# Recurrence of the first mixer: one VectorE operation per state update, from two neighbouring PSUM banks

**Profiler page.** How to read it: one execution, slowest core, us unless ns; L and a number is a source line. 1 busy time by engine, 2 the same in 40 slices (tenths; PEclk the granted TensorE clock), 3 DMA queues, 4 the chain that set the end, 5 groups by cost and what they waited for, 6 DMA issues and landing times.

```text
span 3666.1 us, 54610 instructions
## 1 busy us (share of the span) xinstructions
PE 3512.9 (96%) x21508; PEld 2919.6 (80%) x21508; DVE 1976.5 (54%) x2724; ACT 1468.1 (40%) x2204; POOL 21.4 (1%) x38
## 2 busy tenths in 40 slices
PE   8999996799999999999999999999999999999998
PEld 7888765578887888898678888778888897788887
DVE  4442479854434443335754424765777357567753
ACT  3332432243323332334643324654544247454432
POOL 0000000000000000000000000000000000000000
PEclk9999996699999999999999999999999999999999
DMA  3223220022232223222022233012333330222332
GB/s 128 96 95 98 78 71 9 2 81 97 97 92 85 94 96 96 82 92 81 9 85 96 94 97 95 28 38 90 98 97 96 96 102 13 64 87 95 96 96 91
DMA packets 84098, 296.08 MB, mean 81 GB/s; under 512 B 9504, under 2 KB 9504, under 8 KB 83680
## 3 DMA queue, kind: packets, MB, share of 16 engines
q1 hardware_dynamic: 82512, 288.24, 24.8%
q0 software_dynamic: 1424, 5.51, 0.5%
HBM read 291.61 MB, written 2.10 MB: 80 GB/s over the span
## 4 chain that ended last, share of the span: by engine, by line
PE 88%; DVE 7%; ACT 2%; issue 2%; DMA 1%; SPq 0%; DVEq 0%; ACTq 0%
PE PS L255 23%; PE PS L246 22%; PE PS L247 22%; PE PS L352 2%; PE PS L355 2%; PE PS L353 2%; PE PS L1011 2%; PE PS L1022 1%; PE PS L1035 1%; PE PS L386 1%; DVE WK L2565 1%; DVE H_LO L479 1%; ACT WHI L218 1%; DVE WLO L222 1%; PE PS L393 1%
## 5 line engine op out<-in xcount | busy, mean ns | idle before, releaser
L246 PE MATMUL PS<-WK_R,WHI 128*128 128x512 f32 (+1 forms) x3712 | 1443.2, 389 | 14.9 <-DVE WLO L222 7.9
L247 PE MATMUL PS<-WK_R,WLO 128*128 128x512 f32 (+1 forms) x3712 | 1437.5, 388 | 0.0
L222 DVE TENSOR_TENSOR WLO<-RAW,WHI 128x1024 fp32r<-128x1024 f32 x563 | 689.0, 1224 | 1196.2 <-ACT WHI L218 1193.6
L218 ACT ACTIVATE WHI<-RAW 128x1024 fp32r<-128x1024 f32 x563 | 596.4, 1059 | 1005.9 <-PE PS L255 827.3
L246 PEld LDWEIGHTS PS<-WK_R,WHI 128*128 128x128 f32 x3712 | 698.5, 188 | 167.7 <-issue 23.3
L247 PEld LDWEIGHTS PS<-WK_R,WLO 128*128 128x128 f32 x3712 | 698.5, 188 | 142.2 <-issue 0.7
L255 PE MATMUL PS<-H_LO,WHI 128*128 128x512 f32 x2680 | 671.4, 391 | 3.9 <-DVE H_LO L479 3.8
L255 PEld LDWEIGHTS PS<-H_LO,WHI 128*128 128x128 f32 x2680 | 502.1, 188 | 115.9 <-DVE H_LO L479 13.1
L255 PE MATMUL PS<-HID_LO,WHI 128*128 128x512 f32 x1056 | 263.2, 389 | 0.0
L255 PEld LDWEIGHTS PS<-HID_LO,WHI 128*128 128x128 f32 x1056 | 197.9, 188 | 40.9
L1203 DVE SCALAR_TENSOR_TENSOR SC<-SC,VEC 128x511 f32<-128x511 f32 x176 | 132.2, 751 | 110.4 <-ACT SC L1170 98.5
(11 more groups left out here) (377 smaller groups left out, 3478.2 us busy)
## 6 DMA issues: line engine op xcount, KB each, us to landing
RAW<-in_ffn_gu SPq DMA_DIRECT2D x176, 512.0 KB, 3.4
RAW<-in_f_up SPq DMA_DIRECT2D x88, 512.0 KB, 3.6
RAW<-in_ffn_dn SPq DMA_DIRECT2D x64, 512.0 KB, 3.5
RAW<-in_c_in SPq DMA_DIRECT2D x32, 512.0 KB, 3.5
RAW<-in_f_dn SPq DMA_DIRECT2D x32, 512.0 KB, 3.5
RAW<-in_ffn_dn SPq DMA_DIRECT2D x32, 384.0 KB, 3.2
RAW<-in_a_in SPq DMA_DIRECT2D x22, 512.0 KB, 3.5
RAW<-in_b_out SPq DMA_DIRECT2D x16, 512.0 KB, 3.5
```

Source lines behind the costliest of these rows:

```text
L218: nc.scalar.activation(WHI[:, slot, :], RAW[:, slot, :], ACT.Copy).then_inc(S("w_hi"), 1)
L222: nc.vector.tensor_tensor(WLO[:, slot, :], RAW[:, slot, :], WHI[:, slot, :].bitcast(F32), ALU.subtract).then_inc(S("w_lo"), 1)
L246: pe.matmul(o, WHI[:, slot, w], hi(k), start=(first and b_ == 0), stop=False)
L247: pe.matmul(o, WLO[:, slot, w], hi(k), start=False, stop=False)
```

**Old kernel.**

| | before |
|---|---|
| time, median of 3 runs | 3669.43 us (3666.24 to 3671.0) |
| the profiled execution's own time | 3667.91 us |
| its span in the trace | 3666.1 us |
| TensorE busy | 3512.9 us (96%) |
| VectorE busy | 1976.5 us (54%) |
| ScalarE busy | 1468.1 us (40%) |
| mean granted TensorE clock | 0.978 of full |

**Reference program.**

```python
def rwkv7_scan(r, w, k, v, kk, a):          # (B, T, H, N), H = 8 heads, N = 64
    def step(state, inp):
        r_t, w_t, k_t, v_t, kk_t, a_t = inp
        s_kk = jnp.einsum('bhvk,bhk->bhv', state, kk_t)
        state = (state * w_t[:, :, None, :]
                 - s_kk[..., None] * (kk_t * a_t)[:, :, None, :]
                 + v_t[..., None] * k_t[:, :, None, :])
        y_t = jnp.einsum('bhvk,bhk->bhv', state, r_t)
        return state, y_t
    ...

def mixer_ab(h, ...):
    proj = h @ w_in
    ...
    y = rwkv7_scan(rh, hs(decay), kh, vh, kk, hs(a))
    ...                                      # norm per head, bonus, gate: y_a
    conv = lax.conv_general_dilated(glu, ...)  # 31 taps over 512 features
    y_b = jax.nn.silu(layer_norm(conv, ...))
    return jnp.concatenate([y_a, y_b], axis=-1) @ w_out
```

**Change tried.** The products of the state, `F2 x state`, are laid into PSUM by pair of heads and not by half of the partitions: pairs 0 and 2 into one bank, pairs 1 and 3 into the other, 128 columns each, on all 128 partitions. One VectorE addition reads both banks by one access pattern and writes the whole next state; it signals once where two additions signalled twice. For each of the two pairs of banks the distance between them is one access pattern's step (0 and 1; 3 and 4). The products come in the order that the output products had. Banks 1, 4 and 5 change places in `BA`, `BB`, the transpositions and the fourth `gram`.

```diff
-    BA, BB = [0, 4, 3, 5], [6, 7, 1, 2]
+    BA, BB = [0, 1, 3, 4], [6, 7, 5, 2]
+    PAIRED = ((0, 0), (1, 1), (0, 2), (1, 3), (1, 0), (0, 1), (1, 2), (0, 3))
...
-            turn(f, (3, 5)[f % 2])
+            turn(f, (3, 1)[f % 2])
...
-        gram(3, (1, 2))
+        gram(3, (5, 2))
...
             if c > 1:
-                pe.wait_ge(S("state_ready"), 2 * (c - 1))
+                pe.wait_ge(S("state_ready"), c - 1)
             if c < NCH - 1:
-                for hp in range(NHP):
-                    for par in range(2):
-                        rows = slice(64 * par, 64 * par + 64)
-                        mm = pe.matmul(PS[rows, BA[2 * (c % 2) + par], 64 * hp:64 * hp + 64], F2[c // 8][rows, c % 8, hp, :], state(c)[rows, hp, :],
-                                       start=True, stop=True)
+                for par, hp in PAIRED:
+                    rows = slice(64 * par, 64 * par + 64)
+                    mm = pe.matmul(PS[rows, BA[2 * (c % 2) + hp % 2], 64 * (hp // 2):64 * (hp // 2) + 64], F2[c // 8][rows, c % 8, hp, :],
+                                   state(c)[rows, hp, :], start=True, stop=True)
                 mm.then_inc(S("fs_done"), 1)
-            for par, hp in ((0, 0), (1, 1), (0, 2), (1, 3), (1, 0), (0, 1), (1, 2), (0, 3)):
+            for par, hp in PAIRED:
...
-                dve.wait_ge(S("state_ready"), 2 * (c - 1))
+                dve.wait_ge(S("state_ready"), c - 1)
             d = steps[c % 2]
             st.done(tt(d, state(c), ends[:, :, c:c + 1].to_broadcast([128, NHP, 64]), ALU.mult))
             st.done(tt(d, d, E2[c // 8][:, c % 8], ALU.add))
             conv(1)
             dve.wait_ge(S("fs_done"), c)
-            for par in range(2):
-                rows = slice(64 * par, 64 * par + 64)
-                f_s = PS[rows, BA[2 * (c % 2) + par], 0:256].rearrange("p (h v) -> p h v", h=NHP)
-                tt(state(c + 1)[rows], d[rows], f_s, ALU.add).then_inc(S("state_ready"), 1)
+            lo, hi = BA[2 * (c % 2):2 * (c % 2) + 2]
+            f_s = PS[:, lo:hi + 1:hi - lo, 0:128].rearrange("p a (i v) -> p a i v", i=2)
+            by_bank = lambda x: x.rearrange("p (i a) v -> p a i v", a=2)
+            tt(by_bank(state(c + 1)), by_bank(d), f_s, ALU.add).then_inc(S("state_ready"), 1)
```

More of the change, by code:

```diff
@@ L2423, in act @@
             act.wait_ge(S("rwkv_turned"), f + 1)
-            sc.activation((Vt, At, Bt, Kt)[f // 4][:, f % 4, :], PS[:, (3, 5)[f % 2], :], ACT.Copy,
+            sc.activation((Vt, At, Bt, Kt)[f // 4][:, f % 4, :], PS[:, (3, 1)[f % 2], :], ACT.Copy,
                           scale=-1.0 if f // 4 == 2 else 1.0).then_inc(S("rwkv_placed"), 1)
@@ L2607, in dve @@
         masked(2, (6, 7), Gt, "mupi")
-        masked(3, (1, 2), Qt, "mupin")
+        masked(3, (5, 2), Qt, "mupin")
         conv(68)
```

**Estimate beforehand.** VectorE was taken to bound the recurrence; dropping one 0.45 us addition in 14 steps saves 6.3 us, 3669.4 - 6.3 = 3663.1 us. The stated forecast was 3663.3 us, range 3659 to 3667.

**Outcome.** Run time stayed within half a per cent, down by 0.19%.

The changed kernel took 3660.98 us (median of 16 runs, 3653.04 to 3664.52), against 3667.65 us for the kernel before (16 runs, 3665.72 to 3671.0). The ratio is 0.9981, with a 95% interval of 0.9974 to 0.9989: 6.7 us faster, somewhere between 4.0 and 9.5 us.

The account below looks back on a forecast made before the run.

Parts of the forecast that it names:

- VectorE sets the pace of the recurrence: In the recurrence, VectorE has no idle time in the 2.61 us step; TensorE waits 0.69 us for it every step.
- every part of an addition is on the path: In each recurrence step, one of two half-state additions leaves, 0.45 us from start to start, all of it on the chain.
- The sum: Over the recurrence, 14 steps each lose one 0.45 us addition, 6.3 us in all; what follows moves forward with it.
- The term that was too small: In each recurrence step, the saving was 0.45 us for the removed addition alone, 2.61 us to 2.16 us.
- TensorE's slack: In each recurrence step, the new 2.16 us stays above TensorE's 1.91 us, with about 0.25 us to spare.
- The clock: Behind the recurrence, TensorE's clock may rise sooner, worth some 3 us, or later, giving a part back; neither counted.

**Why the prediction was right, and one term too small.**

**What bound the loop.** The prediction said that VectorE sets the pace of the recurrence and that every part of an addition is on the path. That held: with the addition of the state over all 128 partitions the step fell from 2.61 to 2.03 us at each of the 13 steps between the 14 updates, and the first output copy behind the loop came 37.48 - 29.61 = 7.87 us sooner after the loop's start. The main cause of the faster kernel is the split of the state update by partitions that it no longer has. With the update split by partitions again and all else as changed, the kernel took 3665.29 us against 3665.82 for the kernel before, ratio 1.000 (0.999 to 1.001).

**The sum.** The prediction took out one addition of 0.45 us per step, 14 x 0.45 = 6.3 us, and kept all other gaps. The removed addition was worth that. The term that was too small is what remained: the lower half's addition had itself been starting late, 0.78 us after the convolution tap's start and not 0.67, in 13 of the 14 steps. That is 13 x 0.12 = 1.6 us more, and 6.3 + 1.6 = 7.9 is the loop's measured 7.87 up to rounding. The sign was there to be read: the first step of the loop already had 0.67.

**What made it start late.** It is the partition where an operation starts, against that of the one that last read the same memory; it is not the width or the number of operations. One addition on partitions 0 to 63 alone started 0.67 us behind the tap's start (step 2.03 us), one on partitions 64 to 127 alone 0.78 us (step 2.16 us). The addition on partitions 0 to 63 itself started after 0.78 us where an addition on 64 to 127 stood in the step before it, with three operations on SBUF alone in between, and after 0.67 us where none did. Two additions per step, both over 128 partitions and 128 columns each, had a step of 2.10 us, so a second operation cost only 0.07 us; split by partitions at 256 columns each it cost 0.57, of which the late starts are an estimated 0.23 and the 256 columns the rest. In the kernel before, each half-state addition started at another partition than the operation that had last read the same memory, and was held until all before it had ended. The Trainium skill (VectorE: DVE Perf Modes, section "Two Vector instructions with no wait between them") puts this as a rule for held instructions. The runs here agree in all five kernels with the new banks, and in the first step of the kernel before, whose lower addition isn't held and starts after 0.67 us.

**TensorE's slack.** The prediction had the new step at 2.16 us with 0.25 us to spare over the 1.91 us that TensorE's products take. The step being shorter, the output products end at 657.07 + 1.01 = 658.08 us and the next state products begin at 658.19, so 0.11 us is left. TensorE didn't bind, as predicted, but nearly.

**The clock.** The prediction named some 3 us that an earlier or later rise of TensorE's clock behind the loop could give or take, and counted neither. Within the loop the clock stayed at half, 1.2 GHz, though TensorE was busy for 94% of the stretch and not 72%. Behind the loop TensorE's sums per head, over 128x512, took 5.65 us in place of 6.63, at a granted clock of 0.65 and not 0.55. The faster loop isn't shown to be the cause: with the update split by partitions again in the changed kernel, and so with the slow loop, they took 5.62 us at 0.65. The rows are from the kernel before, the changed kernel and the one with the update split again:

```profile
688.49 6.63 PE L2345 MATMUL PS<-WK,CON 128*128 128x512 f32 x8 [0.70 <-ACT WK L2438]
```

```profile
678.26 5.65 PE L2345 MATMUL PS<-WK,CON 128*128 128x512 f32 x8 [0.70 <-ACT WK L2438]
```

```profile
689.04 5.62 PE L2345 MATMUL PS<-WK,CON 128*128 128x512 f32 x8 [0.70 <-ACT WK L2438]
```

**Why the measured time moved by 6.7 us, and not 7.9.** The rest of the kernel scatters by more than the difference. In the two profiled executions the span fell by 8.2 us, made up of four parts:

| stretch | before | after | difference |
|---|---|---|---|
| start to the loop's first multiplication | 650.36 us | 648.00 us | -2.36 |
| from there to the first copy of `y` | 37.48 us | 29.61 us | -7.87 |
| from there to the output projection's first product | 36.38 us | 35.51 us | -0.87 |
| from there to the end | 2941.88 us | 2944.78 us | +2.90 |

Only the second part is tied to the change. The code ahead of the loop is the same in the five kernels with the new banks, and there the loop began at 647.6 to 650.4 us. The third part lasted 35.49 us in the kernel with the update split again, whose loop is as slow as before, so its 0.87 us need no faster loop. The last part, with the same instructions in all six kernels, lasted 2937.0 to 2948.2 us. What differs there is how long TensorE was busy with the same 15142 instructions, and the granted clock. These are the shortest (two additions over all partitions) and the longest (partitions 0 to 63 alone), each over its last part (the stretch, its length, then busy us of PE, PEld, DVE, ACT, POOL, the granted clock, DMA share, GB/s):

```profile
715.68:3652.70 2937.02, 2866.82 (x15142) 2389.78 (x15142) 1560.46 (x2114) 1235.42 (x1887) 19.05 (x26) 1.00 0.26 83
```

```profile
714.48:3662.70 2948.22, 2875.95 (x15142) 2397.67 (x15142) 1560.51 (x2114) 1235.42 (x1887) 19.03 (x26) 0.99 0.26 83
```

TensorE's busy time makes up 9.1 of the 11.2 us between them. The kernel with the update split again, and so the slow loop, had 2937.1 us, so the length of this part doesn't follow the loop's pace. The clock is granted in different places from one execution to the next. These are windows of the kernel before and then after, far behind the change, with the same columns:

```profile
2330.00:2370.00 40.00, 31.70 (x258) 24.12 (x256) 33.19 (x58) 28.50 (x62) 0.00 (x0) 0.96 0.00 1
2480.00:2500.00 20.00, 18.96 (x89) 14.58 (x88) 12.13 (x17) 8.85 (x18) 0.56 (x1) 1.00 0.38 124
3030.00:3070.00 40.00, 32.94 (x228) 25.13 (x228) 31.03 (x54) 27.23 (x57) 0.00 (x0) 0.87 0.01 1
```

```profile
2330.00:2370.00 40.00, 33.28 (x264) 25.15 (x264) 32.17 (x56) 27.73 (x59) 0.00 (x0) 0.87 0.01 1
2480.00:2500.00 20.00, 18.95 (x83) 14.74 (x82) 10.51 (x15) 6.61 (x14) 0.51 (x1) 0.91 0.34 113
3030.00:3070.00 40.00, 31.70 (x288) 24.60 (x286) 32.99 (x58) 27.97 (x59) 0.00 (x0) 0.96 0.00 1
```

The granted clock is 0.96, 1.00 and 0.87 in the one and 0.87, 0.91 and 0.96 in the other. The interval of the measured gain, 4.0 to 9.5 us, holds both the loop's 7.9 us and the predicted 6.3 us, so that the measured 6.7 lies next to the predicted 6.3 is partly luck: the loop alone gave 1.6 us more than predicted. The predicted time of 3663.3 us also started from the median of three runs, 3669.4 us, where 16 runs had 3667.65. Whether something of the loop's gain is given back later on average is below what these runs can tell. Nor does the time separate one addition per step from two over all partitions (ratios 0.9981 and 0.9977, with overlapping intervals); only the traces do.

**What to carry to other kernels.**

In a serial loop that VectorE paces, split an operation by columns and not by partitions if it has to be split. A second addition cost 0.07 us per step here with 128 columns each on all 128 partitions, and 0.57 us with 256 columns each on 64 partitions: here 64 partitions didn't make an addition shorter than 128 did (0.41 to 0.42 us), and the change of the first partition made both halves start late. When the gain of a merge is summed, look also at the gap ahead of the operation that stays, and compare it with a step of the same loop where the neighbour is missing. And where the gain is some microseconds of 3,660, read it from the stretch of the trace in which it arises.

**What the runs showed of the hardware that was not expected.**

An addition of 64x256 from partition 64 behind an operation from partition 0 starts 0.78 us after it and 0.03 us behind its end; the same addition from partition 0 starts after 0.67 us, 0.08 us ahead of that end. Operations over 128x128 that nothing holds follow each other more closely than they last: two of 0.28 us each took 0.48 us together, where two held ones of 0.41 and 0.42 us took 0.87. TensorE's clock stayed at 1.2 GHz from 660 to 676 us, with the engine busy for 94% of that stretch, and was 2.4 GHz by the end of the sums behind the loop. Two executions with the same loop pace, of the kernel before and of the new banks with the update split by partitions, still spent 6.63 and 5.62 us on these sums.
